# Six RMS norms of a two-block transformer: the last sum of squares goes to TensorE, the reciprocal root is rewritten, and the shared SBUF region moves by 128 bytes

### What does this kernel compute?

```python
def rms_norm_2(x, gain=None):
    xf = x.astype(jnp.float32)
    y = xf * lax.rsqrt(jnp.mean(xf * xf, axis=-1, keepdims=True) + EPS)
    if gain is not None:
        y = y * gain.astype(jnp.float32)
    return y.astype(x.dtype)
...
def hybrid_layer_2(...):
    h = rms_norm_2(x) * (1 + sc_m) + sh_m
    proj = h @ w_in
    ...
    x = x + g_m * (y @ w_out)
    h = rms_norm_2(x) * (1 + sc_f) + sh_f
    gate, up = jnp.split(h @ w_ffn_in, 2, axis=-1)
    x = x + g_f * ((jax.nn.silu(gate) * up) @ w_ffn_out)
    return x
```

### What does the change do?

The adders sum blocks 0 to 6 alone. TensorE contracts their sum with ones and then, in the same accumulation, the squares of block 7 straight from ScalarE's buffer: eight fp32 products in place of four. The division by D moves from VectorE's read of the bank into ScalarE's square (scale D^-0.5). The reciprocal root takes nine VectorE operations in place of eleven, with a scratch tile p in an old parameter tile (lt); it also serves the heads' norms. W0, where the region shared by the stages' tiles begins, is 128 bytes higher.

```diff
-        W0 = (cur[0] + 63) // 64 * 64
+        W0 = (cur[0] + 63) // 64 * 64 + 128
...
             def add_squares(tag, sq, total, key_of=None):
-                for k in range(1, KD):
+                for k in range(1, KD - 1):
...
+                if key_of:
+                    pass_through(key_of(KD - 1))
...
-                nc.scalar.activation(sq[:, k % 2, :], X[:, k, :], ACT.Square).then_inc(
+                nc.scalar.activation(sq[:, k % 2, :], X[:, k, :], ACT.Square, scale=float(D) ** -0.5).then_inc(
...
             def rsqrt(y, v, t):
-                V.tensor_scalar(y.bitcast(I32), v.bitcast(I32), 1, None, ALU.arith_shift_right).then_inc(
+                p = lt[0:y.shape[0], 4:6].rearrange("p a l k -> p (a l k)")[:, 0:y.shape[1]]
+                V.tensor_scalar(y.bitcast(I32), v.bitcast(I32), -0.5, float(0x5F3759DF), ALU.mult, ALU.add).then_inc(
                     step, 1)
                 dve.wait_ge(step, own())
-                V.tensor_scalar(y.bitcast(I32), y.bitcast(I32), -1.0, float(0x5F3759DF), ALU.mult, ALU.add).then_inc(
-                    step, 1)
-                dve.wait_ge(step, own())
-                for _ in range(3):
-                    V.tensor_tensor(t, y, y, ALU.mult).then_inc(step, 1)
...
+                V.tensor_tensor(t, y, y, ALU.mult).then_inc(step, 1)
+                V.tensor_tensor(t, t, v, ALU.mult).then_inc(step, 1)
+                V.tensor_scalar(p, t, 0.375, -1.25, ALU.mult, ALU.add).then_inc(step, 1)
+                V.tensor_tensor(p, p, t, ALU.mult).then_inc(step, 1)
+                V.scalar_tensor_tensor(out=y, in0=p, scalar=1.875, in1=y, op0=ALU.add, op1=ALU.mult).then_inc(step, 1)
+                V.tensor_tensor(t, y, y, ALU.mult).then_inc(step, 1)
+                V.scalar_tensor_tensor(out=t, in0=t, scalar=-0.5, in1=v, op0=ALU.mult, op1=ALU.mult).then_inc(step, 1)
+                V.scalar_tensor_tensor(out=y, in0=t, scalar=1.5, in1=y, op0=ALU.add, op1=ALU.mult).then_inc(step, 1)
...
-            for k in range(1, KD):
+            for k in range(1, KD - 1):
                 dve.wait_ge(sem["square"], value("square", "n1", k))
...
-            def norm(tag, total):
+            def norm(tag, total, newest):
                 adder = "n1_added" if tag == "n1" else "sq_added"
-                pe.wait_ge(sem[adder], value(adder, tag, KD - 1))
                 if tag == "n1":
                     pe.wait_ge(sem["norm_consts"], value("norm_consts"))
                 b = claim("ss", tag)
+                pe.wait_ge(sem[adder], value(adder, tag, KD - 2))
                 for tt in range(NT):
-                    last = nc.tensor.matmul(b[:, tt:tt + 1], total[:, tt * P:(tt + 1) * P], ones[:, 0:1],
-                                            start=True, stop=True)
+                    nc.tensor.matmul(b[:, tt:tt + 1], total[:, tt * P:(tt + 1) * P], ones[:, 0:1],
+                                     start=(tt == 0), stop=False)
+                pe.wait_ge(sem["square"], value("square", tag, KD - 1))
+                for tt in range(NT):
+                    last = nc.tensor.matmul(b[:, tt:tt + 1], newest[:, tt * P:(tt + 1) * P], ones[:, 0:1],
+                                            start=False, stop=(tt == NT - 1))
                 full(last, "ss", tag)
```

More of the change, by code:

```diff
@@ L910, in rsqrt @@
             def rsqrt(y, v, t):
-                V.tensor_scalar(y.bitcast(I32), v.bitcast(I32), 1, None, ALU.arith_shift_right).then_inc(
+                p = lt[0:y.shape[0], 4:6].rearrange("p a l k -> p (a l k)")[:, 0:y.shape[1]]
+                V.tensor_scalar(y.bitcast(I32), v.bitcast(I32), -0.5, float(0x5F3759DF), ALU.mult, ALU.add).then_inc(
                     step, 1)
                 dve.wait_ge(step, own())
-                V.tensor_scalar(y.bitcast(I32), y.bitcast(I32), -1.0, float(0x5F3759DF), ALU.mult, ALU.add).then_inc(
-                    step, 1)
+                V.tensor_tensor(t, y, y, ALU.mult).then_inc(step, 1)
                 dve.wait_ge(step, own())
-                for _ in range(3):
-                    V.tensor_tensor(t, y, y, ALU.mult).then_inc(step, 1)
-                    dve.wait_ge(step, own())
[L921 to L926, removed]
+                V.tensor_tensor(t, t, v, ALU.mult).then_inc(step, 1)
+                dve.wait_ge(step, own())
+                V.tensor_scalar(p, t, 0.375, -1.25, ALU.mult, ALU.add).then_inc(step, 1)
+                dve.wait_ge(step, own())
+                V.tensor_tensor(p, p, t, ALU.mult).then_inc(step, 1)
+                dve.wait_ge(step, own())
+                V.scalar_tensor_tensor(out=y, in0=p, scalar=1.875, in1=y, op0=ALU.add, op1=ALU.mult).then_inc(step, 1)
+                dve.wait_ge(step, own())
+                V.tensor_tensor(t, y, y, ALU.mult).then_inc(step, 1)
+                dve.wait_ge(step, own())
+                V.scalar_tensor_tensor(out=t, in0=t, scalar=-0.5, in1=v, op0=ALU.mult, op1=ALU.mult).then_inc(step, 1)
+                dve.wait_ge(step, own())
+                V.scalar_tensor_tensor(out=y, in0=t, scalar=1.5, in1=y, op0=ALU.add, op1=ALU.mult).then_inc(step, 1)
+                dve.wait_ge(step, own())
             def norm(tag, tmp, gain, shift):
@@ L931, in norm @@
                 b = bank_of("ss", tag)
-                V.tensor_scalar(stat[:, 0, :], b[:, 0:NT], 1.0 / D, EPS, ALU.mult, ALU.add).then_inc(
+                V.tensor_scalar(stat[:, 0, :], b[:, 0:NT], EPS, None, ALU.add).then_inc(
                     sem["read_dve"], mark("read_dve", "ss", tag))
@@ L1717, in hidden @@
                                       start=False, stop=True), "hid", kv)
-            norm("n1", SQS)
+            norm("n1", SQS, RELU[:, (KD - 1) % 2, :])
             project(0)
@@ L1848, in _ @@
                 tag = f"m{L}"
-                norm(tag, SQ2)
+                norm(tag, SQ2, SQT[:, (KD - 1) % 2, :])
                 h = h_pair(tag)
@@ L1987, in _ @@
                             mods(fo_slot(L, half, n))
-            norm("fin", SQ2)
+            norm("fin", SQ2, SQT[:, (KD - 1) % 2, :])
     return note
```

### What did one profiled run look like?

How to read it: one execution, slowest core, us unless ns; L and a number is a source line. 1 busy time by engine, 2 the same in 40 slices (tenths; PEclk the granted TensorE clock), 3 DMA queues, 4 the chain that set the end, 5 groups by cost and what they waited for, 6 DMA issues and landing times. The chain is left out here.

```text
span 1916.3 us, 23439 instructions
## 1 busy us (share of the span) xinstructions
PE 1789.7 (93%) x8351; PEld 1446.4 (75%) x8353; DVE 980.6 (51%) x1729; ACT 722.7 (38%) x1238; POOL 792.4 (41%) x368
## 2 busy tenths in 40 slices
PE   4988989999899999899999999899999899999997
PEld 4865767877778776778888887778776778888885
DVE  7989698756559876243323210559876131101112
ACT  4332365652266454232212222266454232222221
POOL 3345233417354510544445535254510544444442
PEclk9988998999899999999999999899999999999998
DMA  5433132307233210345555422233310222223211
GB/s 212 143 110 121 45 100 78 100 1 270 70 110 99 91 53 12 110 140 189 176 176 197 165 88 88 67 110 99 99 45 12 88 78 98 88 96 102 99 55 44
DMA packets 56057, 197.66 MB, mean 103 GB/s; under 512 B 6929, under 2 KB 7953, under 8 KB 55698
## 3 DMA queue, kind: packets, MB, share of 16 engines
q1 hardware_dynamic: 55954, 196.26, 30.3%
HBM read 194.14 MB, written 2.10 MB: 102 GB/s over the span
## 5 line engine op out<-in xcount | busy, mean ns | idle before, releaser
L453 POOL TENSOR_TENSOR WL<-RAW,WH 128x1024 fp32r<-128x1024 f32 x260 | 662.6, 2554 | 928.2 <-ACT WH L534 712.2
L1578 PE MATMUL bank<-HH,WH 128*128 128x512 f32 x1120 | 440.3, 393 | 11.8 <-POOL WL L453 8.5
L1580 PE MATMUL bank<-HH,WL 128*128 128x512 f32 x1120 | 438.7, 392 | 0.0
L1579 PE MATMUL bank<-HL,WH 128*128 128x512 f32 x1120 | 438.6, 392 | 0.0
L534 ACT ACTIVATE WH<-RAW 128x1024 fp32r<-128x1024 f32 x260 | 271.3, 1051 | 267.4 <-PE bank L1580 241.1
L1578 PEld LDWEIGHTS bank<-HH,WH 128*128 128x128 f32 x1120 | 212.0, 189 | 58.4 <-issue 7.5
L1580 PEld LDWEIGHTS bank<-HH,WL 128*128 128x128 f32 x1120 | 211.9, 189 | 44.7
L1579 PEld LDWEIGHTS bank<-HL,WH 128*128 128x128 f32 x1120 | 212.1, 189 | 44.1
L1514 DVE TENSOR_TENSOR HF<-SILU,bank 128x512 f32<-128x512 f32 x44 | 30.3, 688 | 338.8 <-PE bank L1580 333.3
L1578 PE MATMUL bank<-HDH,WH 128*128 128x512 f32 x352 | 139.1, 395 | 0.0
L1580 PE MATMUL bank<-HDH,WL 128*128 128x512 f32 x352 | 139.0, 395 | 0.0
(11 more groups left out here) (320 smaller groups left out, 2932.0 us busy)
## 6 DMA issues: line engine op xcount, KB each, us to landing
RAW<-in_stream SPq DMA_DIRECT2D x364, 512.0 KB, 3.3
X<-in_xt SPq DMA_DIRECT2D x2, 1024.0 KB, 6.2
out_t<-YA SPq DMA_DIRECT2D x8, 256.0 KB, 2.0
ACC<-in_pos SPq DMA_DIRECT2D x1, 256.0 KB
gains<-in_gains SPq DMA_DIRECT2D x1, 224.0 KB
CS<-in_cs SPq DMA_DIRECT2D x1, 128.0 KB
cw<-in_cw SPq DMA_DIRECT2D x1, 128.0 KB
par<-in_par SPq DMA_DIRECT2D x1, 115.0 KB
```

The lines of the kernel that those rows point to most:

```text
L453: nc.gpsimd.tensor_tensor(lo(k)[:], raw(k)[:], hi(k)[:].bitcast(F32), ALU.subtract).then_inc(sem["passed"], mark("passed", *k))
L1578: nc.tensor.matmul(out, A[0], B[0], start=first, stop=False)
L1579: nc.tensor.matmul(out, A[0], B[1], start=False, stop=False)
L1580: return nc.tensor.matmul(out, A[1], B[0], start=False, stop=last)
```

### How fast was the old version?

| | before |
|---|---|
| time, median of 3 | 1924.19 us (1923.92 to 1924.31) |
| profiled execution, its own time | 1918.18 us |
| its span in the profile | 1916.3 us |
| PE busy | 1789.7 us (93%) |
| DVE / ACT / POOL busy | 980.6 / 722.7 / 792.4 us |
| granted TensorE clock, mean | 0.969 of full |
| POOL sum of squares (L479), one | 1.30 us, 35 of them |

### Faster or slower?

Faster: a run takes 1.2% less time than it did.

| | before | after |
|---|---|---|
| time, median | 1924.06 us (1922.42 to 1924.31, 4 runs) | 1900.57 us (1898.96 to 1903.00, 4 runs) |
| ratio | | 0.9881, 95% interval 0.9864 to 0.9898 |
| profiled execution, its own time | 1918.18 us | 1899.50 us |
| span in the profile | 1916.3 us | 1897.7 us |
| PE / POOL busy | 1789.7 / 792.4 us | 1782.1 / 783.8 us |

The kernel is 23.5 us faster, twice the 11.5 us that were forecast. The two profiled executions differ by 18.6 us only: in 19 later runs the kernel before took 1918.8 to 1927.3 us, so its trace is of a short execution.

The account below looks back on a forecast made before the run. TensorE, busy 93% of the span, was taken as the bound, idle at six norms' chains. Terms 1.3 + 1.5 + 1.5 + 3.9 + 1 - 1.1 + 2.4 + 1 = 11.5 us gave 1912.5 us, range 1907.5 to 1917.5.

Parts of the forecast that it names:

- I expect nothing of the 128 bytes, since every tile keeps its size and order: Shared region's start W0, 128 bytes higher: no effect on the time was expected, as tiles keep size and order.
- the norms' sums: At six norms TensorE idles through the chain from last square; taking block 7's squares directly was put at 8.1 us.
- n1: One of six norms: dropping the last sum gains 0.8 us, a second matmul group costs 1.86; about 1.1 us longer.
- fin: One of six norms: TensorE takes block 7's squares without waiting for GpSimd's sum, so 1.3 us go.
- f0, f1: One of six norms, same shape as fin: 1.3 us, a little more if the clock is still up; summed as 1.5.
- m1: One of six norms: 3.2 us of waiting behind GpSimd's weight tile, 0.8 more if the clock stays up; 3.9.
- m0: One of six norms, where other small matmuls stand before the norm: put at 1 us gained.
- The second group of matmuls: At norm n1: the added group of TensorE matmuls costs 1.86 us at the low clock.
- the clock was low there: At norm n1: TensorE's clock was taken as low, making the second matmul group cost 1.86 us.
- The reciprocal root: Two fewer VectorE steps: 0.4 us per norm, 2.4 in six, and perhaps 1 us in the heads' norms.
- The rival that was named: Long stages slow by a few per cent, or TensorE's clock returns later: 1932 us; slower by over 0.2%, chance 0.06.

### Why was the prediction half right: the norms gave what was forecast, and the 128 bytes gave as much again?

The forecast was 1912.5 us (1907.5 to 1917.5), 11.5 us less; the kernel takes 1900.57 us against 1924.06, a ratio of 0.9881 (0.9864 to 0.9898).

**The step that failed: "I expect nothing of the 128 bytes, since every tile keeps its size and order".** That put at nothing a term that gave 9 to 11.5 us. The gain has two causes of about the same size, and this is one of them: the activations of the output projections and of the feed-forward's second half now lie at a multiple of 256 bytes from the weights' tiles. With the shared region moved by 128 bytes and nothing else, the kernel took 1912.97 us where the kernel before took 1922.54 beside it (ratio 0.9940, 0.9917 to 0.9963: 11.5 us). Matmuls of 512 columns whose moving operand lies in that region started every 232.4 to 233.3 ns and now start every 226.7 ns, at a granted clock of 1.00 in both; the 1440 of them make 9.0 us. What counts is the place of the moving tile relative to the weights' tile. With every tile 128 bytes higher the time stayed (ratio 1.0004) and so did both paces. With the weights' tiles and those above them 128 bytes higher, the untouched activations of the projections went from 226.7 to 232.5 ns and the kernel to 1934.7 us. With the shared region 64 bytes higher it stayed slow, 1924.09 us. Fast were the distances that are a multiple of 256 bytes, slow those of 128 and 192 modulo 256. The profile before already had the sign, which the prediction doesn't use: the matmuls on HDH, the feed-forward's second-half activations in the shared region, had a mean of 395 ns beside 393 for those on HH, the normed blocks outside it, and the timeline 233 beside 227 ns with no engine waited for.

**The other cause: the norms' sums, forecast rightly but for n1.** The chain from the last write of X to the read of its sum lost GpSimd's addition. The sums were put at 8.1 us: 1.3 for fin, 1.5 each for f0 and f1, 3.9 for m1, 1 for m0, less 1.1 for n1. The trace after has 1.2, 1.3 and 1.7, 3.9, 1.6. With the sums alone the kernel took 1912.11 us beside the same 1922.54 (ratio 0.9934, 0.9914 to 0.9954: 12.7 us). M1 is the large one for the reason given: its wait held GpSimd's 2.3 us weight tile too, and the granted clock was 0.50 when TensorE's matmuls came (1.87 us); now it is 0.88 and they take 1.12 us. M1 gives a little back: in both traces with the new sums VectorE's first operation after the read took 0.52 to 0.58 us, in the six others 0.17.

**"N1 loses 1.1 us": the read came later, the norm did not.** VectorE reads the bank at 16.06 us in place of 15.19, but three operations of over 2 us had stood behind it, the last ending at 22.6 us. After, the first of them takes 1.65 us and the last ends at 22.5 us. Their end is set by something other than their own start, so a later start costs little: with the new sums and the old root the spread matmuls begin at 24.20 us, against 24.02 before (23.74 in the whole change, whose root is shorter too). The second group of matmuls (1.84 us) was sized rightly, and 0.2 us of it reached the path. That the clock was low there isn't shown: the profile of the kernel before gives the granted clock as 1.00 from 13.0 to 15.5 us, though the first group takes 1.86 us, as long as at m1 at 0.50.

**The reciprocal root, forecast at 2.4 us in the norms and 1 us in the heads: too small to be told.** Two steps fewer are 0.4 us per norm in the trace (4.65 to 4.26 us from the read to the first normed block); at m1 the slow first operation, which comes with the new sums, took that up. Alone it gave 1920.72 us where the kernel before took 1922.54, ratio 0.9992 (0.9976 to 1.0007): neither nothing nor 3.4 us is ruled out. What it does in the heads' norms wasn't measured. That the sums and the root together came near their forecast of 11.5 us (10.4 and 1.8 us by the medians of the two runs) is in part luck: a loss of 1.1 us at n1 that was 0.2, and a root that shows 2.0 us in the norms where 3.4 were put in all, offset each other.

**The sum.** The three ratios measured alone multiply to 0.9866, and the whole change measured 0.9881; with intervals of about 0.2% on each, no loss or gain by their being together is shown. In the trace, the part from m0's read of the bank to the end fell by 20.4 us (1432.8 to 1412.4): 9.0 from the shift, 8.1 from the sums of f0, m1, f1 and fin, 1.6 from the root, 1.7 not assigned. With all tiles 128 bytes higher, and so neither order nor pace changed, the same part took 1435.1 us, so 2.4 us are within what two traces differ by.

Ahead of m0 the trace of after is 1.8 us later. With all tiles moved by 128 bytes, the program reads its bank at m0 at 487.2 us against 483.5, and most of that arises between 180 and 310 us, in the attention stage. Whether it is a price of the move or the spread of executions stays open. The four other traces with the shared region moved read that bank at 487.2 to 489.4 us, the three with it in its old place at 483.5 to 484.6; but the traces of the kernel before and of the root alone are of executions 4.4 and 3.5 us shorter than their medians. By whole runs such a price is small: with all tiles moved the ratio was 1.0004 (0.9992 to 1.0016).

The rival that was named ("the shifted addresses ... make VectorE, GpSimd or the matmul operands slower") had the right place (the matmul operands) and the wrong sign: the old address was the slow one.

### What carries over to other kernels?

In a kernel that TensorE binds, compare the start-to-start time of its large matmuls tile by tile; where one operand's are a few per cent slower at the same clock, look at how its start lies relative to the stationary tile, and try a distance that is a multiple of 256 bytes. What a faster matmul gives is the whole difference only where TensorE waits for nothing: in the stages where it waited for the next weights, the waits took up what slower matmuls lost. Treat a change of an allocation's base as a change of its own, with its own run. At the joint between two stages, let the engine that waits do the last small piece itself, if the piece's other worker has queued work ahead of it.

### What did the runs show of the hardware that was not expected?

At a granted clock of 1.00, a 128x128 by 128x512 matmul of fp32r parts starts 5.7 to 6.6 ns later after the one before (232.4 to 233.3 ns against 226.7, up to 2.9%) when the starts of its moving and its stationary tile differ by 128 or 192 bytes modulo 256, whichever of the two holds the weights. At a granted clock of 0.50 the difference isn't seen: six matmuls took 2.56 us both with the tiles 128 bytes apart (103.20 to 105.76 us with the weights' tiles moved) and with none (103.16 to 105.72 us before). Other distances weren't tried, nor other types or widths. The Trainium skill, TensorE: Matmul & The Clock Gate, section "Step-by-step: what each phase is for", says that TensorE reads the streamed operand and the weights through two independent ports, so that loading the next weights takes nothing from the running matmul. The first half can't be seen here. These runs speak against the second, to the last 3%: moving the weights' tiles by 128 bytes slowed matmuls whose streamed operand had not moved, from 226.7 to 232.5 ns. That the two reads collide in the memory is a guess that would fit, and no run shows it.

Among VectorE's first four operations of the reciprocal root at n1, two or three took about 2.26 us each, against 0.16 us later, and the slow ones ended at 22.5 to 22.6 us whether the root has nine operations or eleven and whether it began at 15.2 or 16.1 us. In the kernel before the core's DMA engines were busy throughout (share 0.97 from 15.5 to 24 us); what holds VectorE there wasn't tried.
